# A fused diffusion step: where a modulation part's second buffer lies, the order of the first low weights and the last evictions, and a down unit in halves

**Trace summary.** How to read it: one execution, slowest core, us unless ns; L and a number is a source line. 1 busy time by engine, 2 the same in 40 slices (tenths; PEclk the granted TensorE clock), 3 DMA queues, 4 the chain that set the end, 5 groups by cost and what they waited for, 6 DMA issues and landing times.

```text
span 1876.7 us, 26601 instructions
## 1 busy us (share of the span) xinstructions
PE 1816.5 (97%) x10759; PEld 1624.0 (87%) x10759; DVE 1072.0 (57%) x1922; ACT 739.1 (39%) x1148; POOL 328.1 (17%) x283
## 2 busy tenths in 40 slices
PE   6999999999899999999999999999999999999998
PEld 5778987689689889988999999998688989988997
DVE  5416445668469739855543343337136858954974
ACT  4333233454146416644322223224135425633652
POOL 4101110010044125321000000001001014412413
PEclk9999999999999999999999999999999999999999
DMA  9934532752442313333232321244633122222241
GB/s 278 343 140 81 78 118 79 259 145 79 164 129 79 100 48 90 114 123 108 75 106 74 104 71 39 84 128 165 246 90 101 57 79 79 80 91 66 80 158 57
DMA packets 192199, 215.05 MB, mean 115 GB/s; under 512 B 8347, under 2 KB 157587, under 8 KB 187731
## 3 DMA queue, kind: packets, MB, share of 16 engines
q1 hardware_dynamic: 177827, 184.80, 32.0%
q0 software_dynamic: 6176, 17.90, 3.3%
q10 hardware_dynamic: 8080, 10.74, 1.7%
HBM read 195.53 MB, written 13.69 MB: 111 GB/s over the span
## 4 chain that ended last, share of the span: by engine, by line
PE 84%; DVE 8%; issue 2%; ACT 2%; DMA 2%; POOL 1%; SPq 0%; ACTq 0%; DVEq 0%; POOLq 0%
PE PJ L2292 18%; PE PJ L2836 18%; PE PJ L2302 11%; PE PJ L2471 9%; PE AT L2302 9%; PE AT L2836 3%; PE PJ L2442 3%; PE AT L2346 2%; PE AT L2666 1%; PE AT L2270 1%; PE AT L2682 1%; PE PJ L2346 1%; DVE h_both L1569 1%; DVE uT L1552 1%; PE AT L2679 1%
## 5 line engine op out<-in xcount | busy, mean ns | idle before, releaser
L2292 PE MATMUL PJ<-h_both,w_high 128*128 128x320 f32 x1536 | 291.1, 311 | 0.0
L2292 PEld LDWEIGHTS PJ<-h_both,w_high 128*128 128x128 f32 x1536 | 240.9, 188 | 2.8 <-issue 1.7
L2836 PE MATMUL PJ<-h_both,w_high 128*128 128x320 f32 x896 | 207.4, 320 | 15.8 <-ACT pair_mem L1422 7.7
L2836 PEld LDWEIGHTS PJ<-h_both,w_high 128*128 128x128 f32 x896 | 157.3, 197 | 18.3 <-issue 18.3
L2471 PE MATMUL PJ<-w_high,h_both 128*128 128x256 f32 (+1 forms) x672 | 160.2, 329 | 0.0
L1599 DVE TENSOR_TENSOR ring_low<-ring,w_high 128x2048 fp32r<-128x2048 f32 x37 | 84.6, 2288 | 130.4 <-ACT w_high L972 129.4
L743 POOL TENSOR_TENSOR ada_mem<-ring 128x512 f32<-128x512 f32 x32 | 68.8, 2151 | 500.5 <-DMA ring<-in_ffn_w_up 205.4
L2836 PE MATMUL PJ<-h_both,w_low 128*128 128x320 f32 x448 | 143.1, 319 | 0.0
L2836 PE MATMUL PJ<-sums,w_high 128*128 128x320 f32 x640 | 141.7, 309 | 0.0
L2471 PEld LDWEIGHTS PJ<-w_high,h_both 128*128 128x128 f32 x672 | 114.4, 190 | 15.6 <-issue 4.3
L2292 PE MATMUL PJ<-h_both,ring_low 128*128 128x320 f32 x512 | 116.6, 309 | 0.0
(11 more groups left out here) (391 smaller groups left out, 4133.0 us busy)
## 6 DMA issues: line engine op xcount, KB each, us to landing
ring<-in_ffn_w_up SPq DMA_DIRECT2D x88, 512.0 KB, 4.4
ring<-in_ret_w_in SPq DMA_DIRECT2D x24, 1024.0 KB, 7.5
ring<-in_ffn_w_down SPq DMA_DIRECT2D x40, 512.0 KB, 4.7
hT<-in_ada_w SPq DMA_DIRECT2D x14, 1024.0 KB, 7.5
ring<-in_ml_w_in SPq DMA_DIRECT2D x12, 1024.0 KB, 12.2
turn<-in_ada_w SPq DMA_DIRECT2D x8, 1024.0 KB, 6.7
x_saved_dram<-uT POOLq DMA_DIRECT2D x15, 512.0 KB, 5.1
xT<-in_ada_w SPq DMA_DIRECT2D x7, 1024.0 KB, 6.8
```

The source lines that it names most:

```text
L2292: ins = pe.matmul(PJ[:, s, b, 0:HALF], w[:, at + k * step:at + k * step + P], x[:, k, b * HALF:(b + 1) * HALF], start=(k == 0 and n == 0), ...
L2836: ins = pe.matmul(bank, w[slot][:, cut], x[:, k, :], start=(first and k == 0 and n == 0), stop=(k == 3 and n == 2), skip_group_check=not f ...
```

**Starting point.**

| | us |
|---|---|
| median of 3 runs | 1877.25 |
| lowest, highest | 1874.36, 1878.7 |
| profiled execution, its time | 1878.58 |
| profiled execution, its span | 1876.7 |
| PE busy | 1816.5 (97%) |
| DVE busy | 1072.0 (57%) |
| ACT busy | 739.1 (39%) |
| POOL busy | 328.1 (17%) |

**Reference program.**

```python
def modulation(cond, w, b):
    mod = jax.nn.silu(cond) @ w + b
    return [m[:, None, :] for m in jnp.split(mod, 6, axis=-1)]
...
def conv_ffn(u, w_up, conv_w, conv_b, w_down, grid):
    B, T, _ = u.shape
    h = u @ w_up
    ...
    g, up = jnp.split(h, 2, axis=-1)
    return (jax.nn.gelu(g, approximate=True) * up) @ w_down

def trunk(x, cond, ...):
    for i in range(DEPTH):
        sh1, sc1, g1, sh2, sc2, g2 = modulation(cond, ada_w[i], ada_b[i])
        u = rmsnorm(x, norm_gain[i, 0]) * (1 + sc1) + sh1
        ...
        x = x + g1 * rmsnorm(y, norm_gain[i, 1])
        u = rmsnorm(x, norm_gain[i, 2]) * (1 + sc2) + sh2
        f = conv_ffn(u, ffn_w_up[i], ffn_conv[i], ffn_conv_b[i], ffn_w_down[i], grid)
        x = x + g2 * rmsnorm(f, norm_gain[i, 3])
```

**Change tried.** The second buffer of the fifth modulation part moves to the columns of `act_high` and `act_low` that belong to the seventh and eighth tile. Its first two loads are issued behind the loads of the first part's last tiles, the others behind the units between which they are used, and its steps move from runs 3, 7, 11, 13 to 0, 4, 10, 13. Its modulation on VectorE comes after the last evictions, and TensorE waits for it at part 1's second product. VectorE forms the next part's first two low weights (`gate_part`, `sums_part`) ahead of the evictions of the last down unit. At a part's last tile, ScalarE rounds the first down unit's weights in two halves, with the third copy between them and ahead of the activations, and VectorE forms their low parts in two halves around the tile's last subtraction.

```diff
--- before.py
+++ after.py
@@ -214,6 +214,8 @@
 
         ffn_mem = ExitStack()
         w_low = [sb(f"w_low{s}", [P, UNIT], ffn_mem, F32R) for s in range(2)]
+        with ExitStack() as place:
+            act_spare = sb("act_spare", [P, 2, FFN_PARTS[-1][1] * TOK], place)[:, :, PLAIN * TOK:PLAIN * TOK + UNIT // 2]
         act_high = sb("act_high", [P, FFN_PARTS[-1][1], TOK], ffn_mem, F32R)
         act_low = sb("act_low", [P, FFN_PARTS[-1][1], TOK], ffn_mem, F32R)
         sums3 = sb("sums3", [P, 2, 4 * HALF], ffn_mem, F32R)
@@ -223,7 +225,7 @@
 
         p1_copy, u2_copy, u3_copy = (pair_mem[:, n * HALF:(n + 1) * HALF] for n in range(3))
         w_sum3 = pair_mem[:, UNIT:UNIT + 512]
-        gap_places = ((pair_mem[:, 0:UNIT],), tuple(y_tok[:, c, WIDE:2 * WIDE] for c in range(4)))
+        gap_places = ((pair_mem[:, 0:UNIT],), (act_spare[:, 0, :], act_spare[:, 1, :]))
         gap_rows = sq[:, 0, 0:512]
         w_sum12 = ada_mem[:, :, :].rearrange("p s m -> p (s m)")
         w_sum2, w_sum1 = w_sum12[:, 0:512], w_sum12[:, 512:1024]
@@ -362,7 +364,7 @@
         PARTS = [(0, 0), (0, 16), (0, 32), (1, 0), (1, 16), (1, 32)]
         P_START, P_EARLY, P_OUT, P_GAP, P_TURN = 0, (1, 2), 3, 4, 5
         GAP_N = 2 * KT + KT
-        GAP_AT = {3: (0, 1), 7: (2, 3), 11: (4, 5), 13: (6, 7)}
+        GAP_AT = {0: (0, 1), 4: (2, 3), 10: (4, 5), 13: (6, 7)}
         OUT_STEPS = {0: 1, 2: 2, 3: 3, 5: 4, 6: 5, 8: 6, 9: 7}
         OUT1_SLOT = (2, 3, 0, 1, 2, 3)
         OUT1_UNITS = 8
@@ -454,13 +456,11 @@
             def load_gap(k):
 
                 n = GAP_N + k
-                if k == 1:
-                    sp.wait_ge(usum_low, 4)
                 sp.wait_ge(early_made[n % 2], n // 2)
                 if k % 2 == 0:
                     sp.dma_start(gap_places[0][0], ada_unit(P_GAP, k)).then_inc(early_full[0], 16)
                 else:
-                    sp.dma_start(y_tok[:, 0:4, WIDE:2 * WIDE], ada_unit(P_GAP, k).rearrange("p (c m) -> p c m", m=WIDE)
+                    sp.dma_start(act_spare, ada_unit(P_GAP, k).rearrange("p (c m) -> p c m", c=2)
                                  ).then_inc(early_full[1], 16)
 
             def load_turn(k):
@@ -636,18 +636,19 @@
                             for s in range(2):
                                 sp.wait_ge(l_split[s], splits[s].add())
                                 load_ffn(s, i * 2 + (s + 2), first, up)
+                            if layer == 0 and i == 1:
+                                load_gap(0)
+                                load_gap(1)
                     else:
                         n0, n1 = sevens(layer, part)
                         for q in range(n0, n1):
                             for b in range(2):
                                 load_half(q, b, n0)
                     gaps = layer == 0 and part == 0
-                    if gaps:
-                        load_gap(0)
                     for n, (nh, k0, nk) in enumerate(LAST_UNITS[part]):
-                            if gaps and n == 2:
-                                for k in range(1, 4):
-                                    load_gap(k)
+                            if gaps and n >= 2:
+                                load_gap(2 * n - 2)
+                                load_gap(2 * n - 1)
                             if part > 0 and n < 2:
                                 sp.wait_ge(gate_low, n1 - 1 + n)
                                 sp.wait_ge(w4_low, n1 - 1 + n)
@@ -663,8 +664,8 @@
                                 sp.dma_start(dst[:, b, :, :], down[lo:lo + nk // 2 * P, nh * WIDE:(nh + 1) * WIDE].rearrange(
                                     "(k p) m -> p k m", p=P)).then_inc(ring_full[n % 2], 16)
                     if gaps:
-                        for k in range(4, KT):
-                            load_gap(k)
+                        load_gap(6)
+                        load_gap(7)
                 for s in range(2):
                     splits[s].add()
                     uses[s].add(PLAIN)
@@ -1406,7 +1407,13 @@
                                 a.wait_ge(run_done, unit_done(layer, part - 1, 2))
                             high(t + 1, 0, 1024, 2048, w_sum12, w12_high)
                         if t == n1 - 1:
-                            down_high(0, units, (q5_full, n1))
+                            a.wait_ge(ring_full[0], landed[0].add(2) * 16)
+                            a.wait_ge(q5_full, n1)
+                            a.activation(w_high[0][:, 0:1024], ring[0][:, 0:1024], ACT.Copy).then_inc(h_split[0], 1)
+                            a.wait_ge(p7_full, n1)
+                            a.wait_ge(c22_ready, t)
+                            a.activation(u3_copy, GATE_BANKS[t % 2], ACT.Copy).then_inc(u3_out, 1)
+                            a.activation(w_high[0][:, 1024:2048], ring[0][:, 1024:2048], ACT.Copy).then_inc(h_split[0], 1)
                         if ahead:
                             a.wait_ge(p1_full, t + 2)
                             if t >= 0:
@@ -1415,7 +1422,7 @@
                         if before:
                             a.wait_ge(prod_ready, tiles_done(layer, t - 1))
                             a.activation(act_high[:, t - 1 - n0, :], conv[:, 1, :], ACT.Copy).then_inc(acth_ready, 1)
-                        if here:
+                        if here and t < n1 - 1:
                             a.wait_ge(p7_full, t + 1)
                             if t > 0:
                                 a.wait_ge(c22_ready, t)
@@ -2048,14 +2055,29 @@
                     v.wait_ge(usum_high, 4 * layer + n + 1)
                     v.tensor_tensor(sum_low[m], u_sums[m], sum_high[m].bitcast(F32), ALU.subtract).then_inc(usum_low, 1)
 
+                def low(s, lo, hi, src, out):
+                    v.tensor_tensor(w_low[s][:, lo:hi], src, w_high[s][:, lo:hi].bitcast(F32), ALU.subtract
+                                    ).then_inc(out, 1)
+
+                def gate_part(q):
+                    v.wait_ge(gate_high, q + 1)
+                    low(0, 0, 1024, ring[q % 2][:, 0:1024], gate_low)
+
+                def sums_part(q):
+                    v.wait_ge(w12_high, q + 1)
+                    low(0, 1024, 2048, w_sum12, w12_low)
+
+                def half_unit(h):
+                    cut = slice(h * 1024, (h + 1) * 1024)
+                    v.wait_ge(h_split[0], highs[0].add())
+                    ins = v.tensor_tensor(w_low[0][:, cut], ring[0][:, cut], w_high[0][:, cut].bitcast(F32), ALU.subtract)
+                    if h == 1:
+                        ins.then_inc(l_split[0], 1)
+
                 def seven_part(part):
 
                     n0, n1 = sevens(layer, part)
                     units = LAST_UNITS[part]
-
-                    def low(s, lo, hi, src, out):
-                        v.tensor_tensor(w_low[s][:, lo:hi], src, w_high[s][:, lo:hi].bitcast(F32), ALU.subtract
-                                        ).then_inc(out, 1)
 
                     def rows_of(flat, w):
                         return flat.rearrange("p (r w) -> p r w", w=w)
@@ -2073,7 +2095,7 @@
                                 link(ins)
                         ins.then_inc(done, 1)
 
-                    for t in range(n0 - 2, n1 + 1):
+                    for t in range(n0 - 1, n1 + 1):
                         before, here, ahead = n0 <= t - 1, n0 <= t < n1, n0 <= t + 1 < n1
                         if before:
                             v.wait_ge(q3_full, t)
@@ -2093,15 +2115,16 @@
                             v.wait_ge(up_taps, t)
                             v.wait_ge(gelu_ready, tiles_done(layer, t - 1))
                             v.tensor_tensor(conv[:, 1, :], conv[:, 0, :], conv[:, 1, :], ALU.mult).then_inc(prod_ready, 1)
-                        if ahead:
-                            v.wait_ge(w12_high, t + 2)
-                            low(0, 1024, 2048, w_sum12, w12_low)
+                        if ahead and t >= n0:
+                            sums_part(t + 1)
                         if t == n1 - 1:
-                            low_weights(0, units[0][2] * WIDE)
+                            half_unit(0)
                         if here:
                             v.wait_ge(q5_full, t + 1)
                             v.wait_ge(u3_out, t + 1)
                             v.tensor_tensor(C22_BANK, UP_BANKS[t % 2], u3_copy, ALU.subtract).then_inc(c22_ready, 1)
+                        if t == n1 - 1:
+                            half_unit(1)
                         if before:
                             at = t - 1 - n0
                             v.wait_ge(acth_ready, tiles_done(layer, t - 1))
@@ -2115,9 +2138,8 @@
                             v.tensor_tensor(C11_BANKS[(t + 1) % 2], SECOND_BANK, p1_copy, ALU.add).then_inc(c11_ready, 1)
                             v.wait_ge(w3_high, t + 2)
                             low(1, 1024, 1536, w_sum3, w3_low)
-                        if t + 2 < n1:
-                            v.wait_ge(gate_high, t + 3)
```

(12 more changed lines are left out.)

**Effect.** New time over old: 0.9827, so faster.

| | before, us | after, us |
|---|---|---|
| median (4 runs each) | 1875.8 | 1843.35 |
| lowest to highest | 1872.89 to 1878.7 | 1842.82 to 1843.73 |
| profiled execution, its time | 1878.58 | 1843.73 |
| profiled execution, its span | 1876.7 | 1841.9 |
| PE busy | 1816.5 | 1802.4 |

The ratio is 0.9827 with a 95% interval of [0.9814, 0.9841]: 32.5 us faster by the medians, 34.8 us between the two profiled executions. The seven products are now L2859 (L2836 before), the down runs L2327 (L2302), the modulation steps L2295 (L2270), and the third copy of a part's last tile is L1415 (L1422).

The account below looks back on a forecast made before the run. TensorE, busy 97% of the span, was taken as the bound; only idle time and slow stretches could be won. 6.8 + 0.6 + 8.0 + 5.1 + 12.4 = 32.9 us, 2 us kept back: 1846 us, range 1837 to 1863.

Parts of the forecast that it names:

- The modulation part: Layer 0's first down projection: the 6.77 us wait for step 1's modulation unit goes, -6.8 us, plus about 0.6 us of small waits.
- a guard against a new wait for a modulation unit: Steps at runs 0, 4, 10 and 13 leave at least four runs between buffer reuses, so no new DMA wait.
- The starts of the parts: Four starts of later parts: waits on low weights (4.1 us) and issue (3.9 us) behind the last evictions go, -8.0 us.
- The path to a slower kernel: VectorE, waiting for the next part's first weights, holds evictions back 10 us at each of four starts: about 1893 us; slower 0.03.
- The last tiles: Four last tiles: 7.7 us of waiting for ScalarE's third copy shrinks to some 0.6 us each time, -5.1 us.
- the 2 us kept back for small new waits: Allowance of 2 us against the summed gain, for small new waits such as the last product behind the half low weights.
- The clock: Lower granted clock behind the DMA wait, four last tiles and three starts: about 12.4 us, gone if the idle stays short.
- The rival of the clock: Follow-up on the modulation part: clock falls whatever the idle, with bursts of loads; only waits go, -7.4 us; no chance given.

**Why the prediction held, and where it was off.**

**What bounds it.** The prediction said that TensorE, busy 97% of the span, sets the time, and that only its idle time and the slow stretches behind it can be won. That held: the matmuls are the same 10759, and the changed kernel's profiled execution is 34.8 us shorter (medians 1875.8 to 1843.35 us, 32.5 us shorter). Of the 34.8 us, TensorE's idle time gave 20.7 (60.2 to 39.5 us) and its busy time 14.1 (1816.5 to 1802.4 us), the same matmuls at a higher clock.

**The main cause.** Nine waits of TensorE, one of 6.8 us and eight of 1.9 to 2.1 us, went or shrank, and with them the falls of its clock. Idle time removed: 7.1 us for the modulation units, 8.0 us at four starts of parts, and 5.2 us at four last tiles (7.7 to 2.5 us), 20.3 us in all. Behind eight of the nine the granted clock had been 0.53 to 0.67 of full speed in the mean of some 3.6 us; at 1.00 there it gives back 1.6 us behind the modulation wait, 4 x 1.7 us at the last tiles and 3 x 1.6 us at the starts, 13.2 us. Together 33.5 of the 34.8 us. Each piece put alone into the kernel before gained, from 1878.26 us: with the modulation part's new buffer, loads and steps it took 1866.77 us, with the first low weights ahead of the evictions 1864.44 us, with the last tile's copy between two halves 1867.07 us. The product of the three ratios is 0.981, beside 0.983 [0.981, 0.984] for all together.

**The modulation part** was forecast at 6.8 us of wait and 0.6 us of small ones, the long wait being one for a load that was held back by the sums. The small ones were 0.3 us, 7.1 us in all. That the sums held the load back is right: in the kernel before, SyncE's queue stood for them at this load (L463; L2049 forms the sums):

```profile
SPq L463 <- DVE h_both L2049: 34.3, 1, 34.3
```

The changed kernel's trace shows no wait of TensorE there. With the new buffer but the steps in their old places the long wait was gone too, and the stage took 52.1 us instead of 60.6; the new spacing brought it to 49.6 us. So the buffer and its earlier loads carry the larger part, and the spacing 2.5 us. The prediction had named the spacing only as a guard against a new wait for a modulation unit, and counted at least four runs between uses; between runs 10 and 13 there are three, 8.4 us on TensorE, and they were enough. The old spacing cost mainly a 1.8 us wait for down weights, behind the modulation loads in the same queue: a cost in a place that it had not looked at.

**The starts of the parts** were forecast at 8.0 us and gave all of it. The path to a slower kernel, evictions held back by low weights that come late, is real but small. The prediction priced it at 10 us at each of four starts, for which no row stood; with this piece alone it left a 1.1 us wait at one start. There part 1's weights came late, behind the old modulation loads, and VectorE was idle until 529.9 us for the modulation that stood ahead of the low weights in its order. In the full change those loads come earlier and the modulation stands behind the evictions; the low weights are done by 519.6 us, and the last run ends at 522.2 us.

**The last tiles** were forecast to keep 0.6 us of wait each; the trace has 0.62. In the kernel before, ScalarE rounded all 2048 columns and then waited for the activations' product before the copy that TensorE needed (timeline: start, length, engine, line, operation, [idle before]):

```profile
627.12 1.92 ACT L1358 ACTIVATE w_high<-ring 128x2048 fp32r<-128x2048 f32 x1
...
629.49 0.74 ACT L1417 ACTIVATE act_high<-sq 128x640 fp32r<-128x640 f32 x1 [0.45 <-DVE sq L2095]
630.13 0.42 ACT L1422 ACTIVATE pair_mem<-PJ 128x320 f32<-128x320 f32 x1
...
630.69 0.53 PE L2836 MATMUL PJ<-h_both,w_high 128*128 128x320 f32 x2 [1.93 <-ACT pair_mem L1422]
```

In the changed kernel the unit's two halves stand on either side of the copy on ScalarE, and on VectorE one half stands before the subtraction that the last product needs, the other behind it:

```profile
617.59 1.05 ACT L1416 ACTIVATE w_high<-ring 128x1024 fp32r<-128x1024 f32 x1
617.83 1.22 DVE L2073 TENSOR_TENSOR w_low<-ring,w_high 128x1024 fp32r<-128x1024 f32 x1
617.84 0.53 PE L2859 MATMUL PJ<-h_both,w_high 128*128 128x320 f32 x2 [0.62 <-ACT pair_mem L1415]
...
618.96 0.49 DVE L2125 TENSOR_TENSOR AT<-PJ,pair_mem 128x320 f32<-128x320 f32 x1
```

The subtraction ends at 619.45 us and the product ahead of it at about 619.7 us, so nothing waits. With the copy moved and the unit left whole the subtraction did make TensorE wait 0.62 us a part; the halves are worth 1.0 us a part there.

**The term that was off** is the 2 us kept back for small new waits, the last product behind the half low weights among them. No new wait came. The sum without it was 32.9 us; the two traces differ by 34.8 us and the medians by 32.5. The forecast of 1846 us was 2.7 us high: some 1.5 us of that is the kernel before, whose median was 1877.25 us over three runs and 1875.8 us over four, and the rest is less than this term.

**The clock.** The 12.4 us counted for it were right for the profiled execution (13.2 us by its rows), but they were counted as if every wait of 2 us brought a fall with it. It does not. In the traces of the kernel before and of the four kernels with one piece alone or only the copy moved, 28 waits of 1.9 to 2.5 us stood at these places and 20 had a stretch at half speed behind them. That the count of eight falls fitted both profiled executions is therefore in part luck. With only the copy moved, none of four starts with 2.0 us of wait had one. The changed kernel with each last-tile wait made 1.6 us long had none in four either. The Trainium skill, "TensorE: Matmul & The Clock Gate", in its section on the HAM clock gate, says that the gate passes either half of the pulses or all of them by how busy TensorE has lately been, and that its watch runs free of the kernel, so that a slow stretch may begin elsewhere from run to run. The traces agree with the two levels (matmuls of 320 columns 0.147 us apart, or about 0.27 us behind a fall), and with equal waits that end both ways. Why the kernel with only the copy moved had no fall at its starts, and the one with only the modulation part changed eight in eight waits, stays open: it was seen in one profile each, though the four executions with only the copy moved all had a mean clock of 0.994 or 0.995, against 0.987 to 0.990 for the kernel before on that chip.

**The rival of the clock**, that it falls at these places whatever TensorE does, say with the bursts of loads, does not hold: behind the first modulation steps the loads ran at 315 GB/s with the clock at 1.00, and each piece alone raised the clock behind the waits it removed.

**What to carry to other kernels.**

Where TensorE is nearly always busy, price a wait with what stands behind it: here 2 us of idle cost 2 us, and in 20 of 28 cases about 1.6 us more at half clock. Look at such a wait for the short operation that ends it and for what stands ahead of it in its engine's order; moving a 0.45 us copy ahead of work that TensorE does not need yet, and cutting a 2 us operation around it, took 1.3 us of idle off each part. Look too at what stands ahead in the engine's order and waits: with only the low weights moved, VectorE was idle for 18.55 us for a modulation, and low weights whose high parts were ready at 527.9 us began at 530.4 us. A load that shares a queue holds back those behind it: ask of every late load which wait of the queue stood ahead of it.

**What the runs showed of the hardware beyond the expected.**

- Between otherwise gapless matmuls, whether the granted clock fell went with the length of the wait, but not with it alone. Waits of 0.6 us (12 in three kernels), of 1.6 us (4) and one of 1.8 us had no fall; 28 waits of 1.9 to 2.5 us had 20; behind a wait of 2.8 us in layer 0, which the change leaves in place, the clock was 0.50 to 0.72 in all eight traces; and behind the 6.8 us waits it was 0.50 to 0.63. In a last tile's 24 products such a fall cost 1.5 us (5.28 us against 3.75). The row of the 1.8 us wait, from the kernel with the old spacing, and that of the 2.8 us wait in the changed kernel:

```profile
505.00:509.00 4.00, 4.00 (x18) 1.00 0.68 266
...
834.40:838.00 3.60, 3.25 (x17) 0.59 1.01 319
```

- The clock makes much of the spread between executions. Seven runs of the kernel before on one chip went from 1872.65 us at a mean clock of 0.992 to 1884.35 us at 0.986: 0.6% of clock is 11.3 us, and the times differ by 11.7 us. The four runs of the changed kernel lie within 0.9 us.
